# Expert weights of a mixture-of-experts stage read in another order of rows

## The diff under test

The row that goes to partition p as its k-th tile was row p * K + k of the matrix, with K = 8 for w1 and w3 and 4 for w2; it becomes row k * 128 + p. In DRAM the four rows of w1 that a load brings to one partition lay side by side (4 x 2 KB = 8 KB); now they lie 128 rows apart (four runs of 2 KB). For w2 the two rows (2 x 4 KB) are now two runs of 4 KB. To match, the gather and the transposes of the hidden values read 128 neighbouring columns in place of every eighth or every fourth one. The numbers of loads, matmuls and bytes stay as they were. The last hunk lies in the branch for experts with more than 64 tokens.

```diff
--- before.py
+++ after.py
@@ -145,9 +145,9 @@
 
         rec_w_in = A["rec_w_in"][0].rearrange("(k p) n -> p k n", p=P)
         rec_w_out = A["rec_w_out"][0].rearrange("(n p) d -> p n d", p=P)
-        w1 = A["moe_w1"][0].rearrange("e (p k) f -> e p k f", p=P)
-        w3 = A["moe_w3"][0].rearrange("e (p k) f -> e p k f", p=P)
-        w2 = A["moe_w2"][0].rearrange("e (p k) d -> e p k d", p=P)
+        w1 = A["moe_w1"][0].rearrange("e (k p) f -> e p k f", p=P)
+        w3 = A["moe_w3"][0].rearrange("e (k p) f -> e p k f", p=P)
+        w2 = A["moe_w2"][0].rearrange("e (k p) d -> e p k d", p=P)
 
 
 
@@ -800,7 +800,7 @@
             pe.wait_ge(mo["pos"], 1)
             for k in range(KT):
                 for t in range(TT):
-                    i = nc.tensor.matmul(bank[k][:], x_tok[:, t, k::KT], onehot[:, t, :],
+                    i = nc.tensor.matmul(bank[k][:], x_tok[:, t, k * P:(k + 1) * P], onehot[:, t, :],
                                          start=(t == 0), stop=(t == TT - 1))
                 i.then_inc(mo["gath"], 1)
             pe.wait_ge(mo["gath_ev"], KT)
@@ -840,7 +840,7 @@
             def turn(e, p):
                 pe.wait_ge(mo["h"], e + 1)
                 for k in range(4):
-                    i = nc.tensor.transpose(bank[7][:, k * P:(k + 1) * P], h_e[:, k::4], ident[:])
+                    i = nc.tensor.transpose(bank[7][:, k * P:(k + 1) * P], h_e[:, k * P:(k + 1) * P], ident[:])
                 i.then_inc(mo["tr"], 1)
 
             def combine(e, p, first=False, last=False):
```

## The program it belongs to

```python
def expert_block(args):
    xb, e = args
    hdn = jax.nn.silu(xb @ w1[e]) * (xb @ w3[e])
    return hdn @ w2[e]
# w1, w3: (32, 1024, 512) float32; w2: (32, 512, 1024) float32
```

## The kernel as it stood

| | before |
|---|---|
| median of 3 runs | 1813.59 us (1813.29 to 1815.53) |
| the profiled execution | 1813.29 us, span 1811.6 us |
| PE busy | 1698.3 us (94%) |
| DVE, ACT busy | 715.1 us (39%), 446.4 us (25%) |
| DMA, mean over the span | 218 GB/s, 395.22 MB |
| DMA packets | 162701, of them 138064 under 8 KB |
| expert weight loads | 192 of 1024 KB, median 12.1 us from issue to landing |

### Its profile

One profiled execution on the slowest core, in us unless ns is written; L12 is line 12 of the kernel. 1 busy time (PEld: TensorE's weight loads), 2 busy tenths in 40 slices (PEclk: granted clock), 3 DMA queues, 4 the chain that ended last, 5 costly groups with the idle time before them and its releaser, 6 DMA issues.

```text
span 1811.6 us, 21717 instructions
## 1 busy us (share of the span) xinstructions
PE 1698.3 (94%) x9124; PEld 1223.8 (68%) x9124; DVE 715.1 (39%) x991; ACT 446.4 (25%) x511; POOL 61.7 (3%) x104
## 2 busy tenths in 40 slices
PE   8996899999999989999998799999999999999998
PEld 7744333333333328999864479998999877769997
DVE  1675211111111126444313654446544513345455
ACT  1341100000000013433101134433434203324332
POOL 2000000000000000000100000000000000000000
PEclk9997999999999999999899799999999996599999
DMA  7606499999999998555134065554655431046500
GB/s 203 216 24 255 163 421 422 422 422 422 422 421 422 422 392 307 184 186 186 46 139 139 24 236 193 177 192 155 210 186 185 140 106 58 1 161 233 187 23 24
DMA packets 162701, 395.22 MB, mean 218 GB/s; under 512 B 10914, under 2 KB 111392, under 8 KB 138064
## 3 DMA queue, kind: packets, MB, share of 16 engines
q1 hardware_dynamic: 159904, 385.67, 57.0%
q0 software_dynamic: 2736, 8.68, 1.4%
HBM read 393.28 MB, written 1.05 MB: 218 GB/s over the span
## 4 chain that ended last, share of the span: by engine, by line
PE 73%; DMA 15%; DVE 8%; issue 2%; SPq 2%; ACT 1%; POOL 1%; POOLq 0%; DVEq 0%; ACTq 0%
PE bank L1234 27%; DMA ring<-in_moe_w_dram 14%; PE bank L1247 11%; PE bank L823 4%; PE bank L836 4%; PE bank L586 3%; PE bank L1439 3%; PE bank L1365 3%; PE bank L852 2%; PE bank L639 2%; PE bank L1350 2%; PE bank L1655 2%; SPq L280 2%; PE bank L1643 2%; PE bank L1681 1%
## 5 line engine op out<-in xcount | busy, mean ns | idle before, releaser
L823 PE MATMUL bank<-ring,arena 128*64 128x512 f32 x1024 | 259.7, 602 | 25.0 <-DMA ring<-in_moe_w_dram 20.8
L823 PEld LDWEIGHTS bank<-ring,arena 128*64 128x64 f32 x1024 | 102.6, 137 | 158.5 <-issue 73.9
L1234 PE MATMUL bank<-x_hi,split_u_hi 128*128 128x256 f32 x688 | 194.9, 283 | 0.0
L1234 PE MATMUL bank<-x_lo,split_u_hi 128*128 128x256 f32 x688 | 194.7, 283 | 0.0
L1234 PE MATMUL bank<-x_hi,split_u_lo 128*128 128x256 f32 x688 | 194.7, 283 | 0.0
L1234 PE MATMUL bank<-x_lo,split_g_hi 128*128 128x256 f32 x656 | 185.6, 283 | 0.0
L1234 PE MATMUL bank<-x_hi,split_g_lo 128*128 128x256 f32 x656 | 185.6, 283 | 0.0
L1234 PE MATMUL bank<-x_hi,split_g_hi 128*128 128x256 f32 x656 | 185.6, 283 | 0.0
L1160 DVE TENSOR_TENSOR split_g_lo<-ring,split_g_hi 128x2048 fp32r<-128x2048 f32 x47 | 107.7, 2292 | 138.0 <-ACT split_g_hi L1154 138.0
L1014 DVE SCALAR_TENSOR_TENSOR arena<-arena,work 128x256 f32<-128x256 f32 x32 | 15.4, 480 | 311.3 <-PE bank L852 311.3
L1160 DVE TENSOR_TENSOR split_u_lo<-ring,split_u_hi 128x2048 fp32r<-128x2048 f32 x45 | 103.1, 2292 | 75.7 <-ACT split_u_hi L1154 75.7
(11 more groups left out here) (319 smaller groups left out, 2371.3 us busy)
## 6 DMA issues: line engine op xcount, KB each, us to landing
ring<-in_moe_w_dram SPq DMA_DIRECT2D x192, 1024.0 KB, 12.1
ring<-in_ffn_w_in_dram SPq DMA_DIRECT2D x88, 1024.0 KB, 5.1
ring<-in_ffn_w_out_dram SPq DMA_DIRECT2D x44, 1024.0 KB, 5.0
ring<-in_ml_w_in_dram SPq DMA_DIRECT2D x12, 1024.0 KB, 5.0
ring<-in_rec_w_in_dram SPq DMA_DIRECT2D x10, 1024.0 KB, 11.3
ring<-in_at_w_in_dram SPq DMA_DIRECT2D x6, 1024.0 KB, 5.1
ring<-in_rec_w_out_dram SPq DMA_DIRECT2D x5, 1024.0 KB, 13.6
gb_row<-in_ln_g_dram POOLq DMA_DIRECT2D x8, 512.0 KB, 7.6
```

What stands on the lines that cost most here:

```text
L823: i = nc.tensor.matmul(bank[4 + p][64 * j:64 * j + 64, :], xe[p][:, k, :], unit_view(n, 4)[:, k % 4, :], start=(k == 0), stop=(k == KT - 1))
L1234: i = nc.tensor.matmul(up_bank(kind, s_)[:, m * T:(m + 1) * T], w, xp_[b][:, k, :], start=(k == 0 and j == 0), stop=(k == KT - 1 and j == 2))
```

## Timing with the edit

Run time went up by 1.7%.

The kernel after takes 1845.88 us (median of 4 runs, 1843.27 to 1849.02), the kernel before on the same chip 1813.88 us (4 runs): 32.0 us more. Over all 37 executions of the kernel after (median 1845.28 us, 31.4 us more) the ratio is 1.0172, with a 95% interval of 1.0160 to 1.0183.

A forecast was written before the change was run, and what follows sets the result against it. The prediction took the expert stage to be bound by transfers on fully occupied DMA engines, and summed 1813.6 + 34 (finer packets) - 1 (contiguous weight reads) = 1846 us, range 1820 to 1870 us.

The forecast's parts named there:

- main term: Expert stage's 180 loads: finer packets lower the rate from 422 to about 390 GB/s, costing +34 us.
- a small one: Gather's 32 weight loads: contiguous reads save 0.5 us, perhaps 1 us; -1 us in the sum.
- The stage is bound by transfers, with little slack on TensorE: Expert stage, 300 to 600 us: DMA engines full at 422 GB/s; TensorE, 95% busy, has only 20.8 us of slack.
- The price of a packet: Expert loads: 640 more packets cost 0.41 us, so 299 more cost 0.19 us a load, +34 us over 180.
- The rival that only packets under 2 KB are slow: Expert loads: 2 KB packets still run at 422 GB/s, time near 1812 us; chance 0.12 for within 0.2%.
- TensorE's contiguous reads save about 1 us: Weight loads fall from 209 to 192 ns; gather's 32 save 0.5 to 1 us, the loop's are hidden behind DMA.
- The terms of the sum: Whole kernel: +34 us for finer packets in the expert loads, -1 us for the gather's contiguous reads, onto 1813.6 us.

## Review

### Why the prediction was right in its main term, and wrong in a small one

The main cause: the expert stage is bound by its 180 loads of 1 MB, and cutting them into 2 KB and 4 KB packets in place of 8 KB lowered the rate of the saturated DMA engines from 422 to 394 GB/s. The kernel went from 1813.88 to 1845.88 us. In the profiled executions, whose spans differ by 31.3 us, 30.9 us of that lie between the first and the last of those loads.

- *The stage is bound by transfers, with little slack on TensorE: held.* The DMA share was 1.01 before and is 1.04 after. Over the whole kernel, TensorE's idle time before the products with w1 and w3, put down to expert weights, rose from 20.8 to 46.8 us. (The prediction set these 20.8 us beside the stretch from 300 to 600 us; the row it took them from covers 240 to 760 us.) The busy time of those matmuls rose as well, from 259.7 to 267.2 us, while the median one kept its 592 ns. Of these 7.5 us some 2.8 belong to one expert: from 660 to 680 us in the trace after, its 32 products were busy 11.1 us, against 8.3 us for those of an expert elsewhere. The granted clock there, 1.00 (2.4 GHz) before, was 0.73 in the mean from 670 to 675 us, after waits of 1.14 and 1.64 us for weights with two matmuls between them. That the rest are waits hidden between overlapping matmuls is likely, but not shown.

- *The price of a packet: held, a little high.* The prediction took 0.63 ns a packet (over 16 engines) from feed-forward loads with packets of 1 KB and 4 KB that ran saturated at 363 GB/s, assumed a straight line, and expected about 390 GB/s (its own terms give 392) and +34 us. Four mixes of sizes give this series (a load's time is 1.0486 MB over the rate; some 16 packets under 512 B that the trace shows for each load, before and after, are left out):

| packets a load, mean | w1, w3 / w2 | GB/s, 240 to 640 us | us a load | kernel, against before |
|---|---|---|---|---|
| 128 | 8 KB / 8 KB | 422 | 2.485 | |
| 256 | 4 KB / 4 KB | 410 | 2.558 | +13.6 us |
| 384 | 2 KB / 8 KB | 398 | 2.635 | +26.6 us, +27.7 us |
| 427 | 2 KB / 4 KB (the change) | 394 | 2.661 | +32.0 us |

  The first and the last row, from the traces before and after:

```profile
240.00:640.00 400.00, 381.18 (x1600) 150.02 (x1598) 65.37 (x135) 31.44 (x53) 17.12 (x28) 1.00 1.01 422
```

```profile
240.00:640.00 400.00, 358.59 (x1500) 114.64 (x1499) 60.53 (x125) 29.66 (x50) 15.35 (x25) 1.00 1.04 394
```

  From the first row to the last, 299 packets cost 0.176 us, 0.59 ns each; to the second row it is 0.57 and to the third 0.59, the same within the rounding of the rates. On one of the 16 engines that is about 9.4 ns a packet (an estimate, 16 times 0.59 ns), alike for cuts to 4 KB and to 2 KB. Why a packet of the feed-forward loads comes out somewhat dearer, at 0.63 ns, is not shown.

- *Packets and not addresses: shown.* With rows, addresses and TensorE's strided reads as before, and only the places in SBUF alternated so that w1 and w3 came in 2 KB packets, the kernel lost 27.7 us at 398 GB/s; with the change made to w1 and w3 alone it lost 26.6 us, at 398 GB/s too. Nor is it a ceiling on packets per microsecond: the feed-forward loads pass 3487 packets in 12 us (291 a microsecond), the expert loads after the change 49826 in 300 us (166). Where on its way a packet spends the extra time is not shown. The Trainium skill ("DMA: Bandwidth & Descriptors", Why small descriptors are slow) says that the bus inside a DMA engine has "a fixed ~3-cycle overhead per packet". The trace agrees that each packet adds a fixed time (0.57 to 0.59 ns over 16 engines in all three steps). At the 850 MHz that the same page of the Trainium skill gives for the fabric (Specifications), three cycles would be 3.5 ns, an estimate. On this they differ: the runs give about 9.4 ns, and the measurement decides.

- *The rival that only packets under 2 KB are slow, which would have left some 1812 us: fell.* With 4 KB packets for every expert load the kernel already lost 13.6 us.

- *TensorE's contiguous reads save about 1 us: wrong. The weight loads got shorter by more than that step took, and the kernel gained nothing by it.* The prediction compared the strided weight loads of the transposes (209 ns in the mean) with contiguous ones of 192 ns that belong to the feed-forward products and load another type (float32r). The right partner is the same instruction after the change:

```profile
L803 PEld LDWEIGHTS bank<-arena,x_tok x32: 312/314/340, 172.3 to 186.8; 128*128 128x128 f32 x32
L803 PE MATMUL bank<-arena,x_tok x32: 592/592/1247, 172.3 to 187.3; 128*128 128x512 f32 x32
```

```profile
L803 PEld LDWEIGHTS bank<-arena,x_tok x32: 190/190/337, 173.3 to 188.3; 128*128 128x128 f32 x32
L803 PE MATMUL bank<-arena,x_tok x32: 592/592/1222, 173.3 to 188.7; 128*128 128x512 f32 x32
```

```profile
L843 PEld LDWEIGHTS bank<-ident,arena x128: 195/211/219, 206.1 to 666.0; 128*128 128x128 f32 x128
```

```profile
L843 PEld LDWEIGHTS bank<-ident,arena x128: 137/140/143, 207.6 to 697.7; 128*128 128x128 f32 x128
```

  These are the gather (line 803) before and after and the transposes (line 843) before and after, minimum, median and maximum in ns. A transpose's weight load fell by 71 ns, not 17, and the gather's by 124 ns. It still bought nothing. The gather's weight loads run under its matmuls, which kept their 592 ns: at the full clock (granted 1.00, 2.4 GHz) one weight load followed the other every 0.43 us before and after. From its first to its last matmul the gather took 15.0 us before and 15.4 us after (172.3 to 187.3, 173.3 to 188.7); after a wait of 5 us for VectorE it began at a granted clock of 0.50 (1.2 GHz) in both traces, and after the change that lasted longer, with 0.63 and 0.50 granted from 174 to 176 us. In the loop TensorE waits for transfers. With the reads alone changed and all loads as before, the kernel took 1815.22 us against 1815.48 us (ratio 0.9989 to 1.0009). The terms of the sum, +34 and -1 us, are each off, by some 2 us and by 1 us, and the errors point against each other; besides, 1813.6 + 34 - 1 is 1846.6, which the prediction cut to 1846. That 1846 us met 1845.88 us so closely is in part luck.

### What to carry to other kernels

Where a stage moves bytes on DMA engines that are already full, price a change of layout by its packets: count them per load from the longest run that is contiguous on both sides (2 KB pieces alternated in SBUF cost 27.7 us, 2 KB rows apart in DRAM 26.6 us), read the cost of one from another stretch of the same trace that is saturated with other sizes, and multiply; here that price came out about 7% high. A side of the change that makes an engine's instructions faster is worth nothing while that engine waits for the transfers or hides them under longer instructions. For the price of a tile's instruction, compare with the same instruction and type, not with the nearest one of the same shape.

### What the runs showed of the hardware

The rate did not level off at 4 KB: 410 GB/s with 4 KB packets, 422 with 8 KB, both on full engines (DMA shares 1.03 and 1.01). And the stride of a weight load's columns costs TensorE more than the prediction took. Median weight loads of 128x128 float32 took 314 ns in the gather with a stride of 32 bytes, 190 ns without a stride, and 197 ns with the stride of 8 bytes of the run with 4 KB packets; in the transposes they took 211 ns with a stride of 16 bytes and 140 ns without. Nearly all of these loads ran at a granted clock of 1.00 (2.4 GHz): the transposes throughout, the gather from 176 us in the trace before and from 178 us in the other two. At the start of the gather, after the wait for VectorE, the granted clock was 0.50 (1.2 GHz); there a weight load took 0.34 us with the stride of 32 bytes and 0.34 us without, so the stride showed its cost only at the higher clock.
